# Decoder layer on one core: the first modulation's shift and scale columns in pairs with projection units between their groups, and the state scan folded twice

### What is the reference?

```python
mod = (jax.nn.silu(c) @ w_ada + b_ada).reshape(bsz, N_MOD, 1, D_MODEL)      # w_ada: 2048 x 12288
shift1, scale1, gate1, shift2, scale2, gate2 = (mod[:, i] for i in range(N_MOD))
h = _layer_norm(x) * (1 + scale1) + shift1          # x: 512 prompt rows, and 64 sample rows
proj = h @ w_in                                     # w_in: 2048 x 4104; q, k, v, f_logit, u
logf = jax.nn.log_sigmoid(f_logit + b_f)
...                                                 # attention with forget gates
# state space part: h_t = lam * h_{t-1} + (B u)_t per group and state, y = C h + D u
_, _, h_re, h_im = lax.associative_scan(combine, (ar, ai, bu_re, bu_im), axis=1)
...                                                 # output projection, second modulation, MLP
```

### Which lines change?

The 64 first loads take the tables in the order shift 0, scale 0, shift 1, scale 1 and so on, so a quarter of the depth can be modulated after each pair. They go through six buffers of which three lie elsewhere, all tables accumulate in one PSUM bank instead of two, and the eight weight loads of the first projection chunk are issued among them. From the 14th pair of loads on, TensorE does three units after each pair; a unit is one depth slice and one row tile of the first chunk, 80 units in all. The forget-gate product stands after 60 units, its logarithm is taken at the end of the first chunk, and the later tables' loads are placed in chunks 1 to 6. The prompt rows come through three buffers. At a chunk's end the tiles are evacuated before the sample rows' sum. In the state scan the joined chunks are joined once more (lambda to the 32nd): 16 serial steps, and two rounds of filling in. The last results go directly into Hd, four table loads (adx) are issued before the K store, and the wbd memset is in two halves.

```diff
+        FIRST = [0, 4, 1, 5, 2, 6, 3, 7]
+        W_AT = {16: 0, 18: 1, 22: 2, 36: 3, 40: 4, 46: 5, 52: 6, 58: 7}
+        ROWS_AT = {4: 0, 5: 1, 6: 2, 9: 3, 11: 4}
+        UNIT0, UNITS = 13, 3
...
+            for g in range(ADA1 * NGC):                                   # SyncE
+                if g >= 6:
+                    e.wait_ge(S("ada_used"), g - 5)
+                e.dma_start(ring[g % 6][:, :, :], ada_src(FIRST[g // NGC], g % NGC)).then_inc(
+                    S(ADA_FULL[g % 6]), 16)
+                if g in W_AT:
+                    load_p(W_AT[g])
...
-            for n in range(ADA1):                                         # TensorE
-                if n >= 2:
-                    e.wait_ge(S("ada_g"), n - 1)
-                for q in range(NGC):
+            for i in range(4 * ADA1):
+                n = i // 4
+                if i % 4 == 0 and n >= 1:
+                    e.wait_ge(S("ada_g"), n)
+                for g in (2 * i, 2 * i + 1):
                     e.wait_ge(S(ADA_FULL[g % 6]), 16 * (g // 6) + 16)
...
+                        mm = nc.tensor.matmul(ps[5][32 * j:32 * j + 32, :], scT[:, k, :], ring[g % 6][:, k2, :],
                                               start=k < 4, stop=k >= KC - 4)
                     mm.then_inc(S("ada_used"), 1)
+                if i % 4 == 0 and n >= 1:
+                    ada_turn(n - 1)
+                if i in ROWS_AT:
+                    t = ROWS_AT[i]
+                    turn_pe(e, "a", xrow[t % 3], t)
+                if i >= UNIT0:
+                    for x in range(UNITS):
+                        unit(done + x)
+                    done += UNITS
             ada_turn(ADA1 - 1)
+            while done < 12 * TILES:
+                unit(done)
+                done += 1
             e.wait_ge(S("wf"), 1)
+            forget(range(12))
+            forget(range(12, KC))
...
+            while done < KC * TILES:
+                unit(done)
+                done += 1
...
-            for j in range(0, NCH, 2):                                    # VectorE, the scan
-                V.tensor_tensor(rt[:, 0], Hst[:, j], l16r, ALU.mult)
-                own(V.tensor_tensor(rt[:, 1], Hst[:, j], l16i, ALU.mult))
-                own(V.tensor_tensor(rt[:, 0], rt[:, 0], Sj[:, j + 1], ALU.add))
-                V.tensor_tensor(Hst[:, j + 2, 0], rt[:, 0, 0], rt[:, 1, 1], ALU.subtract)
-                own(V.tensor_tensor(Hst[:, j + 2, 1], rt[:, 0, 1], rt[:, 1, 0], ALU.add))
...
+            own(V.tensor_tensor(o3, o3, tmp, ALU.add))
...
+            for j in range(0, NCH, 4):
+                V.tensor_tensor(rt[:, 0], Hst[:, j], l32r, ALU.mult)
+                own(V.tensor_tensor(rt[:, 1], Hst[:, j], l32i, ALU.mult))
+                own(V.tensor_tensor(rt[:, 0], rt[:, 0], Sj[:, j + 3], ALU.add))
+                V.tensor_tensor(Hst[:, j + 4, 0], rt[:, 0, 0], rt[:, 1, 1], ALU.subtract)
+                own(V.tensor_tensor(Hst[:, j + 4, 1], rt[:, 0, 1], rt[:, 1, 0], ALU.add))
...
+            own(V.tensor_tensor(h2, h2, o1, ALU.add))
+            own(V.tensor_tensor(h2[:, :, 1], h2[:, :, 1], o3[:, :, 1], ALU.add))
+            V.tensor_tensor(h2[:, :, 0], h2[:, :, 0], o3[:, :, 0], ALU.subtract).then_inc(S("hst"), 1)
...
+            V.tensor_tensor(hodd[:, 1, 1], ho[:, :, 1], od[:, :, 1], ALU.add).then_inc(S("Hd"), 1)
+            V.tensor_tensor(hodd[:, 0, 1], ho[:, :, 0], od[:, :, 0], ALU.subtract).then_inc(S("Hd"), 1)
```

More of the change, by code:

```diff
@@ L229, in program @@
         badar = at("badar", [NMOD * KC, P], R0 + 16384)
-        xrow = [at(f"xrow{i}", [P, D], R0 + 33280 + 8192 * i) for i in range(2)]
+        xrow = [at(f"xrow{i}", [P, D], R0 + x) for i, x in enumerate((33280, 41472, 0))]
+        ring = [at(f"ring{i}", [P, GK, CW], x) for i, x in enumerate((R0 + 53760, X0 + 24576, X0 + 28672))] + adr
         xv = at("xv", [P, KC, SEQ], X0 + 32768)
@@ L388, in turn_pe @@
                     e.wait_ge(S(name + "_val"), NGR * rnd + i - 1)
-                acc = ps[turn_bank(i) if rnd else 4 + i % 2]
+                acc = ps[turn_bank(i) if rnd else 4 + 2 * (i % 2)]
                 if t < NT:
@@ L949, in program @@
         bbt = at("bbt", [P, GP, GC], W0 + 119296)
-        dd = at("dd", [32, GP, 32], W0 + 115200)
+        dd = at("dd", [32, GP, 32], W0 + 110592)
         expi = at("expi", [P, GP], R0 + 61056, I32)
@@ L985, in program @@
         L16 = at("L16", [P, 2, GP], R0 + 60416)
+        L32 = at("L32", [P, 2, GP], R0 + 60672)
         h0r = at("h0r", [P, 2, 2, P], R0 + 16384)
@@ L994, in program @@
         assert pos[0] + 4096 <= W0
-        adx = [at(f"adx{i}", [P, GK, CW], W0 + 73728 + 4096 * i) for i in range(4)]
+        adx = [at(f"adx{i}", [P, GK, CW], W0 + x) for i, x in enumerate((83968, 88064, 118784, 114688))]
         selj = at("selj", [P, 32], FIN0)
@@ L1016, in adw_load @@
             e.dma_start(adw_buf(g)[:, :, :], ada_src(ORD[ADA1 + g // NGC], g % NGC)).then_inc(
-                S(f"adb_full{g % 3}"), 16)
+                S(f"adb_full{g % 3}") if g < GR else S("adx_full"), 16)
         def adw_pe(e, g):
@@ L1084, in s_sp @@
             e.wait_ge(S("k_out"), 16)
+            e.wait_ge(S("s_acc"), NX)
+            e.wait_ge(S("X_im"), NX)
+            e.wait_ge(S("Y_re"), 2)
+            e.wait_ge(S("Y_im"), 2)
+            for g in range(GR, GR + 4):
+                adw_load(e, g)
             e.wait_ge(S("K_ev"), 8)
@@ L1088, in s_sp @@
             e.wait_ge(S("ada_used"), NGC * ADA - 4)
-            for g in range(GR, GR + 4):
-                adw_load(e, g)
             e.wait_ge(S("k_out"), 32)
@@ L1117, in s_sp @@
                 if b == 2:
-                    e.wait_ge(S("wbd0"), 1)
+                    e.wait_ge(S("wbd0"), 2)
                     for r in range(8):
@@ L1212, in s_pe @@
                     adw_turn(e, K_TURN[b])
-            for g in range(GR + 1, GR + 4):
-                e.wait_ge(S(f"adb_full{g % 3}"), ADB0[g % 3] + 16 * (g // 3) + 16)
+            e.wait_ge(S("adx_full"), 64)
             e.wait_ge(S("scan_end"), B("scan_end") + 1)
@@ L1229, in states @@
                 mm.then_inc(S("h_T"), 1)
-            e.wait_ge(S("Hd"), 2)
+            e.wait_ge(S("Hd"), 4)
             e.wait_ge(S("S_ev"), NX)
@@ L1291, in s_pool @@
             e.wait_ge(S("s_acc"), NX)
-            nc.gpsimd.memset(wbd[:, :, :, :], 0.0).then_inc(S("wbd0"), 1)
+            nc.gpsimd.memset(wbd[:, 0:4, :, :], 0.0).then_inc(S("wbd0"), 1)
             e.wait_ge(S("pageid"), 16)
@@ L1297, in s_pool @@
             e.wait_ge(S("ada_used"), NGC * ADA)
+            nc.gpsimd.memset(wbd[:, 4:8, :, :], 0.0).then_inc(S("wbd0"), 1)
             nc.gpsimd.memset(one[:, :], 1.0).then_inc(S("one"), 1)
@@ L1442, in s_dve @@
             e.wait_ge(S("eye16"), 1)
+            e.wait_ge(S("Kbd"), 1)
             dsh = [32, GP, 32]
@@ L1482, in s_dve @@
[L1482 to L1485, removed]
+            V.tensor_tensor(rt[:, 0], L16[:, :], l16r, ALU.mult)
+            own(V.tensor_tensor(rt[:, 1], L16[:, :], l16i, ALU.mult))
+            V.tensor_tensor(L32[:, 0], rt[:, 0, 0], rt[:, 1, 1], ALU.subtract)
+            own(V.tensor_tensor(L32[:, 1], rt[:, 0, 1], rt[:, 1, 0], ALU.add))
@@ new lines, in s_dve @@
+            HQ = NCH // 4
+            o1, o3 = (Sj[:, 0:NCH].rearrange("p (a b) i g -> p a b i g", b=4)[:, :, b] for b in (1, 3))
+            wide = [P, HQ, GP]
+            w16r, w16i = (L16[:, i].unsqueeze(1).to_broadcast(wide) for i in (0, 1))
+            tmp = Hst[:, 33:33 + HQ]
+            for i in (0, 1):
+                ins = V.tensor_tensor(tmp[:, :, i], o1[:, :, i], w16r, ALU.mult)
+            own(ins)
+            own(V.tensor_tensor(o3, o3, tmp, ALU.add))
+            for i in (0, 1):
+                ins = V.tensor_tensor(tmp[:, :, i], o1[:, :, 1 - i], w16i, ALU.mult)
@@ new lines, in s_dve @@
+            own(ins)
+            V.tensor_tensor(o3[:, :, 0], o3[:, :, 0], tmp[:, :, 0], ALU.subtract)
+            own(V.tensor_tensor(o3[:, :, 1], o3[:, :, 1], tmp[:, :, 1], ALU.add))
+            l32r, l32i = (L32[:, i].unsqueeze(1).to_broadcast(sh) for i in (0, 1))
+            for j in range(0, NCH, 4):
[4 more added lines that the diff above has]
+                own(V.tensor_tensor(Hst[:, j + 4, 1], rt[:, 0, 1], rt[:, 1, 0], ALU.add))
@@ new lines, in s_dve @@
+            h4, h2 = (Hst[:, 0:NCH].rearrange("p (a b) i g -> p a b i g", b=4)[:, :, b] for b in (0, 2))
+            V.tensor_tensor(h2[:, :, 0], h4[:, :, 0], w16r, ALU.mult)
+            V.tensor_tensor(o3[:, :, 0], h4[:, :, 1], w16i, ALU.mult)
+            V.tensor_tensor(h2[:, :, 1], h4[:, :, 1], w16r, ALU.mult)
+            own(V.tensor_tensor(o3[:, :, 1], h4[:, :, 0], w16i, ALU.mult))
+            own(V.tensor_tensor(h2, h2, o1, ALU.add))
+            own(V.tensor_tensor(h2[:, :, 1], h2[:, :, 1], o3[:, :, 1], ALU.add))
@@ L1487, in s_dve @@
+            V.tensor_tensor(h2[:, :, 0], h2[:, :, 0], o3[:, :, 0], ALU.subtract).then_inc(S("hst"), 1)
```

(244 more changed lines are left out.)

34 lines of the change are left out of this document (5 added, 29 removed), and 4 rows, old and new, of the table REUSED.

### What does the profiler show before the change?

One profiled execution on the slowest core, in us unless ns is written; L12 is line 12 of the kernel. 1 busy time (PEld: TensorE's weight loads), 2 busy tenths in 40 slices (PEclk: granted clock), 3 DMA queues, 4 the chain that ended last, 5 costly groups with the idle time before them and its releaser, 6 DMA issues.

```text
span 3243.7 us, 40867 instructions
## 1 busy us (share of the span) xinstructions
PE 3015.3 (93%) x16417; PEld 2296.3 (71%) x16417; DVE 1391.6 (43%) x2253; ACT 886.8 (27%) x1291; POOL 342.2 (11%) x296
## 2 busy tenths in 40 slices
PE   6899999989788889899699999999999999999997
PEld 1566667745565555688588888888888888888876
DVE  2522212257434334576533443334433344433568
ACT  1311111244133224244421222212222122221224
POOL 1100000152012110012110000000000000000110
PEclk9999999879699889899799999999999999999999
DMA  9766666255579999765222222222222222223352
GB/s 337 232 203 200 193 199 161 68 70 172 134 235 340 352 352 365 288 197 176 85 78 89 81 79 89 79 85 85 78 83 81 89 80 85 78 78 111 99 163 89
DMA packets 249905, 497.64 MB, mean 153 GB/s; under 512 B 48707, under 2 KB 59187, under 8 KB 247979
## 3 DMA queue, kind: packets, MB, share of 16 engines
q1 hardware_dynamic: 239188, 456.38, 44.7%
q0 software_dynamic: 10528, 38.64, 4.0%
HBM read 473.54 MB, written 21.37 MB: 153 GB/s over the span
## 4 chain that ended last, share of the span: by engine, by line
PE 54%; DVE 4%; issue 1%; ACT 1%; DMA 0%; DVEq 0%; ACTq 0%; SPq 0%
PE ps L327 8%; PE ps L329 8%; PE ps L328 8%; PE ps L322 7%; PE ps L323 7%; PE ps L324 7%; PE ps L332 4%; PE ps L331 4%; DMA raw<-in_w_down 0%; DVE xlo L2171 0%; DVE yt L2492 0%; DVE yt L2703 0%; DVE yt L2482 0%; DVE yt L2641 0%; DVE yt L2640 0%
## 5 line engine op out<-in xcount | busy, mean ns | idle before, releaser
L294 DVE TENSOR_TENSOR wlo<-raw,whi 128x1024 fp32r<-128x1024 f32 x361 | 452.5, 1255 | 887.3 <-ACT whi L289 887.1
L289 ACT ACTIVATE whi<-raw 128x1024 fp32r<-128x1024 f32 x361 | 380.9, 1056 | 1169.5 <-PE ps L332 1090.9
L322 PE MATMUL ps<-xhi,whi 128*128 128x512 f32 x1408 | 553.7, 393 | 14.4 <-DVE kT L2849 4.5
L324 PE MATMUL ps<-xhi,wlo 128*128 128x512 f32 x1408 | 549.3, 390 | 0.0
L323 PE MATMUL ps<-xlo,whi 128*128 128x512 f32 x1408 | 549.3, 390 | 0.0
L327 PE MATMUL ps<-whi,rhi 128*128 128x512 f32 x960 | 376.1, 392 | 5.0 <-DVE rsm L2627 3.9
L329 PE MATMUL ps<-wlo,rhi 128*128 128x512 f32 x960 | 374.4, 390 | 0.0
L328 PE MATMUL ps<-whi,rlo 128*128 128x512 f32 x960 | 374.3, 390 | 0.0
L322 PEld LDWEIGHTS ps<-xhi,whi 128*128 128x128 f32 x1408 | 265.2, 188 | 86.1 <-issue 27.9
L324 PEld LDWEIGHTS ps<-xhi,wlo 128*128 128x128 f32 x1408 | 265.2, 188 | 55.9
L323 PEld LDWEIGHTS ps<-xlo,whi 128*128 128x128 f32 x1408 | 265.4, 189 | 54.0
(11 more groups left out here) (536 smaller groups left out, 3600.0 us busy)
## 6 DMA issues: line engine op xcount, KB each, us to landing
pg<-in_cache_k SPq DMA_DIRECT2D x128, 512.0 KB, 8.1
pg<-in_cache_v SPq DMA_DIRECT2D x128, 512.0 KB, 5.6
raw<-in_w_up SPq DMA_DIRECT2D x128, 512.0 KB, 3.6
raw<-in_w_down SPq DMA_DIRECT2D x128, 512.0 KB, 3.8
adr<-in_w_ada SPq DMA_DIRECT2D x127, 512.0 KB, 5.9
raw<-in_w_in SPq DMA_DIRECT2D x64, 512.0 KB, 5.4
raw<-in_w_o SPq DMA_DIRECT2D x49, 512.0 KB, 5.0
raw<-in_w_ada SPq DMA_DIRECT2D x33, 512.0 KB, 7.0
```

The lines of the kernel that those rows point to most:

```text
L289: nc.scalar.activation(whi[gl % NW][:, :, :], rawt(g)[:, :, :], ACT.Copy).then_inc(S("w_hi"), 1)
L294: nc.vector.tensor_tensor(wlo[gl % NW][:, :, :], rawt(g)[:, :, :], whi[gl % NW][:, :, :].bitcast(F32), ALU.subtract).then_inc(S("w_lo"), 1)
L322: nc.tensor.matmul(acc[:, :], hw[:, k2, n], hi[:, k, :], start=st, stop=False)
L324: mm = nc.tensor.matmul(acc[:, :], lw[:, k2, n], hi[:, k, :], start=False, stop=en)
```

### What were the times without the change?

| what | before |
|---|---|
| time, median of 2 runs (lowest to highest) | 3240.91 us (3239.9 to 3241.93) |
| the profiled execution's own time / its span | 3245.39 us / 3243.7 us |
| TensorE matmul busy | 3015.3 us (93%) |
| VectorE busy | 1391.6 us (43%) |
| ScalarE busy | 886.8 us (27%) |
| GpSimd busy | 342.2 us (11%) |
| mean granted TensorE clock | 0.956 |
| HBM read, rate over the span | 473.54 MB, 153 GB/s |

### What was expected?

The prediction took loads at 361 GB/s to bound the first stage until about 114 us, and TensorE to bound the projection. From 3240.9 us it took 20 us (front) and 5 us (scan): 3216 us, range 3203 to 3230 us.

### Did it help?

Faster: a run takes 1.0% less time than it did.

| what | before | after |
|---|---|---|
| time, median of 2 runs | 3240.91 us | 3207.87 us (3207.07 to 3208.67) |
| ratio, 95% interval | 1 | 0.9897 (0.9877 to 0.9917) |
| the profiled execution's own time / its span | 3245.39 / 3243.7 us | 3207.07 / 3205.3 us |
| last product with a first table (start) | 113.1 us | 133.1 us |
| first transposes behind the projection | 632.4 us | 597.7 us |

The kernel became 33 us faster (27 to 40 us by the interval). The two profiled executions differ by 38.4 us and place it: 34.7 us are gone by the first transposes behind the projection, and 3.7 us more from there to the end (2611.3 us against 2607.6 us).

What follows compares the result with a forecast made beforehand.

Steps and rivals of the forecast that it cites:

- The front: Table stage and first projection chunk, up to the projection: units moved among the table loads give about 20 us.
- late start and the single PSUM bank: Table stage: units begin only at the 14th pair and TensorE waits for ScalarE's copy between tables; 3 us off.
- the forget product: First projection chunk: the forget-gate product no longer waits; 2 us put back.
- The scan: State scan: sixteen fewer steps save 15.7 us, added operations cost 10 us, direct writes save 2 us; 5 us counted.
- the rest not counted on: TensorE's 14.7 us wait before the last tables: loads issued earlier, but output products still need Mb through DRAM, issue unchanged.
- no idle: Projection: TensorE is the limit, 196 matmuls in 40 us, 0.204 us each, without idle time.
- The way to the other side: Table stage from the 14th pair: TensorE limits, loads pause, copies stall; front loses 5 us, about 3243 us. No chance given.

### Why the sum came out at 33 us and not at 25 us

The main cause of the outcome is that 57 of the first projection chunk's 80 units run on TensorE while it would wait for the modulation tables' loads: with all units behind the tables, and the rest of the change kept, 21 of the 33 us are lost (3231.93 us, ratio 0.9962 in place of 0.9897).

- *The front, 20 us (33 us of units taken out, 11.6 us of extra loads put in, 3 us off for late start and the single PSUM bank, 2 us for the forget product).* The mechanism was right, and the front's change alone gained 18 us (ratio 0.9943, interval 0.9924 to 0.9961). That the sum came so close is partly luck, as a cost and a gain in it were both set too low, and the two errors cancel. With the front alone the last table product starts 18.3 us later than before (131.4 us against 113.1 us), where 11.6 + 3 us were counted; from there to the first transposes behind the projection it takes 39.6 us less (479.7 us against 519.3 us), where 33 + 2 us were counted. The 33 us took 0.204 us for a matmul, from a window in which 40 of the 196 matmuls were 32-column products of the later tables; 512-column matmuls, as a unit has them, start 0.227 us apart in it, and 160 of them are 36 us. In the changed kernel the moved units, with two weight loads, cost the table stage 13 us (its last product at 133.1 us against 119.9 us without them) and shorten what follows by 35 us. TensorE and DMA were both full in the stretch with units, 61.68 us busy of 63.5 us at DMA share 1.00, so three units a pair left little room; other numbers were not tried. The Trainium skill, in "Perfetto Trace Analysis", Optimization Strategy, says that where the most contended engine changes over time, interleaving the regimes may help; the times agree, with 21 us.
- *The scan, 5 us (15.7 us of steps saved, 10 us of added operations, 2 us for direct writes, the rest not counted on).* Right in size: alone it gained 6 us (interval 2 to 11). The steps cost 0.98 us as before, the added operations 10.7 us, and between the last K result and the first product with Hd 22.5 us became 16.0 us with the scan alone and 17.6 us in the changed kernel. About 3 us of it are given back later. From that first product to the end, the three traces with the old scan took 2398.9, 2400.4 and 2399.4 us, the four with the new one 2403.2, 2403.9, 2402.6 and 2401.3 us. Where the loss lies the traces do not settle: to the first product with cached values it is 156.6 to 160.1 us with the old scan and 158.3 to 160.7 us with the new one. What makes it was not tried.
- *The step that failed is the one left out: the order at chunk ends was given nothing.* Putting the tiles' evacuation ahead of the sample rows' sum gave 8 us alone (ratio 0.9974, interval 0.9960 to 0.9988), and putting the old order back into the changed kernel cost 12 us (ratio 0.9933). The prediction read "no idle" from a window of 40 us inside one chunk; the waits at the chunk's two ends lay outside it. They were 2.1 to 3.0 us each, 19.6 us in all, and 8.4 us after, because TensorE no longer waits for the sample rows' sum before the tile that it needs is copied. Two of them in the kernel before were followed by some 3 us at half the granted clock, 512-column matmuls taking 0.63 instead of 0.39 us, which costs about 1.5 us each time by an estimate from these durations. 18 + 6 + 8 = 32 us, the measured 33 us within the intervals. That the time still fell inside the range of 3203 to 3230 us is luck as far as these 8 to 12 us go: nothing in the sum stood for them.
- *The way to the other side (TensorE becomes the limit from the 14th pair on, the ring drains late, the loads pause, the table copies stall; the front loses 5 us).* The first half came: TensorE was full, the loads moved 339 GB/s in place of 361 (92 to 114 us), and the table stage grew by some 4 to 5 us more than was counted. The second did not: the single bank's copies held TensorE for 1.4 us in all, its waits for table weights fell from 27.2 to 11.7 us, and the units' time was saved behind. The price of 3243 us put on this way does not follow from its terms either: 5 us lost at the front and 5 us gained in the scan leave 3241 us.

What stays open: with the new order at chunk ends alone, the profiled execution was 15.4 us ahead at the end of the projection, the median of the times only 8 us. The shorter waits (19.6 us to 8.3 us there) and the two clock tails make up about 14 of the 15.4 us. But this execution was the fastest of its ten runs, 10 us under their median (3226.67 us against 3236.96 us), and single runs of one kernel spread over 8 to 22 us here with a mean granted clock between 0.951 and 0.962. What makes them spread was not tried. The chunk ends' share is 8 to 12 us by the times.

### What carries over to other kernels?

Where a stage waits for loads and the next one is bound by TensorE, work of the next stage can be cut into small units and put into the waits, as soon as its inputs come in pieces; price it by the matmuls moved, at the pace of those matmuls and not of a mixed window, less the loads that come with them, and look for the window where both are full. At the end of each accumulation, copy first what the next accumulation's first bank waits for, and what is needed later last: here a few lines gave a quarter to a third of the gain. A window that lies inside one period shows no wait of the period's ends; take whole periods.

### What did the runs show of the hardware?

A gap of TensorE of 2 to 3 us can cost more than its length. In the kernel before, behind waits of 2.21 us (up to 128 us), 2.77 us (up to 457 us) and 2.09 us (up to 576 us), the granted clock fell to 0.5 or 0.6 for some 3 us, but behind another wait of 2.77 us (up to 522 us) it stayed at 1.00. In the changed kernel, whose waits there are 1.8 us at most, it was 1.00 in every window of 50 to 83 us from 114 to 598 us. In its stretch from 16 to 57 us, bound by loads, it was 0.75 against 0.96 before; whether that cost anything was not tried.
